# Diagonal blocks of scores in the second recurrence: placed by ScalarE in place of VectorE

### What does this kernel compute?

```
dec   = exp(where(s <= t, b[t] - b[s], -inf))              # per channel
att   = einsum('td,sd,tsd->ts', q, k, dec)                 # scores
o     = einsum('td,dv->tv', q * exp(b), state) + att @ i
state = state * exp(b_last)[:, None] + (k * exp(b_last - b))^T @ i
```

### What does the change do?

The function `blocks_placed` leaves VectorE's queue. Its copies stand in `assembled` on ScalarE, between the copies of level 5 and those of level 6. Their wait for `ac` goes with them; their wait for the outputs of the chunk before is one that `assembled` has already made.

```diff
@@ assembled(m), scalar
                         for one, two in zip(early_quarters[d], late_quarters[d]):
                             act.copy(B[d]["AT"][one, :, two], small(d, LEVELS - 2)[one])
                     for d in lanes:
+                        act.wait_ge(S["ac"][d], (m + 1) * SMALL_LEVELS)
+                        for rows in QUARTERS:
+                            last = act.copy(B[d]["AT"][rows, :, rows], B[d]["AC"][rows, :, :])
+                        last.then_inc(S["as"][d], 1)
+                    for d in lanes:
                         one, two = FIRST[d], SECOND[d]
                         act.wait_ge(S["a"][d], (m + 1) * LEVELS)
                         act.copy(B[d]["AT"][one, :, two], small(d, LEVELS - 1, W)[one]).then_inc(S["af"][d], 1)
@@ vector
-                def blocks_placed(m, d):
-                    dve.wait_ge(S["ac"][d], (m + 1) * SMALL_LEVELS)
-                    dve.wait_ge(S["o"][d], m) if m else dve.wait_ge(S["mk"][0], 5)
-                    for rows in QUARTERS:
-                        last = dve.tensor_copy(B[d]["AT"][rows, :, rows], B[d]["AC"][rows, :, :])
-                    last.then_inc(S["as"][d], 1)
@@
-                    for d in lanes:
-                        blocks_placed(m, d)
                     if m + 1 < CH:
                         for n in range(2):
                             for d in lanes:
                                 scaled(m + 1, d, n)
```

### What does the profiler show before the change?

The page is one execution under the profiler, slowest core; times in us unless marked ns, Lnnn a source line. Parts: engine busy times, 40 slices in busy tenths (PEclk is TensorE's granted clock), DMA queues, the critical chain, the costliest instruction groups (busy, mean ns, idle before and its releaser), DMA issues. The chain is left out here.

```text
span 2839.5 us, 48429 instructions
## 1 busy us (share of the span) xinstructions
PE 2726.6 (96%) x20434; PEld 2226.6 (78%) x20434; DVE 1513.2 (53%) x2273; ACT 1199.3 (42%) x1941; POOL 850.1 (30%) x476
## 2 busy tenths in 40 slices
PE   8989988999999999899989999999999999999999
PEld 6777877888888877778778888888787778888887
DVE  7565577357526475655863565364886543521120
ACT  5564665233212245645742332222545543442331
POOL 2343020024444423520200344443002224344433
PEclk9989999999999999899999999999999999999999
DMA  5102103333323331021033333232522223333322
GB/s 177 58 4 88 60 3 98 100 115 96 104 82 104 89 98 53 4 89 60 3 113 96 111 97 110 83 108 71 123 76 75 65 65 98 97 97 97 97 82 82
DMA packets 414585, 236.30 MB, mean 83 GB/s; under 512 B 24244, under 2 KB 404770, under 8 KB 413730
## 3 DMA queue, kind: packets, MB, share of 16 engines
q1 hardware_dynamic: 413490, 233.18, 28.2%
q10 hardware_dynamic: 880, 0.02, 0.0%
HBM read 226.88 MB, written 6.29 MB: 82 GB/s over the span
## 5 line engine op out<-in xcount | busy, mean ns | idle before, releaser
L2425 POOL TENSOR_TENSOR WLO<-RAW,WHI 128x1024 fp32r<-128x1024 f32 (+1 forms) x199 | 522.1, 2629 | 964.5 <-ACT WHI L2261 964.5
L146 PE MATMUL PS<-HHI,WHI 128*128 128x512 f32 x2016 | 795.8, 395 | 5.4 <-DVE WLO L3157 2.2
L147 PE MATMUL PS<-HLO,WHI 128*128 128x512 f32 x2016 | 787.2, 390 | 0.0
L148 PE MATMUL PS<-HHI,WLO 128*128 128x512 f32 x2016 | 786.7, 390 | 0.0
L146 PEld LDWEIGHTS PS<-HHI,WHI 128*128 128x128 f32 x2016 | 379.9, 188 | 98.1 <-issue 7.4
L147 PEld LDWEIGHTS PS<-HLO,WHI 128*128 128x128 f32 x2016 | 380.2, 189 | 80.3 <-issue 2.6
L148 PEld LDWEIGHTS PS<-HHI,WLO 128*128 128x128 f32 x2016 | 380.1, 189 | 79.8
L2261 ACT CAST WHI<-RAW 128x1024 fp32r<-128x1024 f32 (+1 forms) x202 | 221.7, 1102 | 508.4 <-PE PS L148 492.8
L2414 DVE TENSOR_TENSOR X<-X,PS 128x512 f32<-128x512 f32 x48 | 33.0, 688 | 334.1 <-PE PS L148 334.1
L3219 POOL TENSOR_TENSOR WLO<-RAW,WHI 128x1280 fp32r<-128x1280 f32 x31 | 91.3, 2947 | 317.7 <-ACT WHI L3102 317.7
L2397 DVE SCALAR_TENSOR_TENSOR ACC<-GP,PARS,ACC 128x512 f32<-128x512 f32 x88 | 163.0, 1853 | 3.1
(11 more groups left out here) (502 smaller groups left out, 4757.2 us busy)
## 6 DMA issues: line engine op xcount, KB each, us to landing
RAW<-in_w_up SPq DMA_DIRECT2D x88, 512.0 KB, 3.7
RAW<-in_w_mlp SPq DMA_DIRECT2D x64, 512.0 KB, 4.0
RAW<-in_w_in SPq DMA_DIRECT2D x46, 512.0 KB, 3.8
RAW<-in_w_down SPq DMA_DIRECT2D x32, 704.0 KB, 4.4
RAW<-in_w_in SPq DMA_DIRECT2D x20, 1024.0 KB, 5.0
RAW<-in_w_gate SPq DMA_DIRECT2D x32, 512.0 KB, 4.0
RAWQ<-in_w_in SPq DMA_DIRECT2D x24, 512.0 KB, 3.7
RAW<-in_w_out SPq DMA_DIRECT2D x24, 512.0 KB, 5.2
```

What stands on the lines that cost most here:

```text
L146: e.matmul(out, wh, xh, start=first and n == 0, stop=False)
L147: e.matmul(out, wh, xl, start=False, stop=False)
L148: last = e.matmul(out, wl, xh, start=False, stop=final and n == len(quads) - 1)
L2425: pool.tensor_tensor(slot(WLO, u), source(u), slot(WHI, u), ALU.subtract).then_inc(lo_s, 1)
```

### How long did it take before?

| | |
|---|---|
| median of three runs | 2848.97 us |
| the profiled execution's own time | 2841.33 us |
| its span, first to last instruction | 2839.5 us |
| TensorE (PE) busy | 96% of the span |
| VectorE (DVE) busy | 53% |
| ScalarE (ACT) busy | 42% |
| GpSimd (POOL) busy | 30% |
| mean granted TensorE clock | 0.982 |

### Did it help?

Change in run time: +0.62%.

The changed kernel took 2865.29 us as the median of four runs (2864.03 to 2868.26), the kernel before 2849.22 beside it: a ratio of 1.0062, with a 95% interval of 1.005 to 1.0075. That is 16.1 us slower. Measured a second time, beside more runs of before, it gave 1.0052 (1.0037 to 1.0068). The forecast was 2861.4 us, slower, with a range of 2854 to 2870.

What follows compares the result with a forecast made beforehand. It took TensorE to bound the handover, with ScalarE 0.4 us behind: 2.45 us of copies less slack delay six handovers by about 2.1 us, 12.4 in all, on 2848.97 giving 2861.4 us, range 2854 to 2870.

Steps and rivals of the forecast that it cites:

- What bounds the handover: Where one chunk gives way to the next, TensorE is latest, ScalarE 0.4 us behind it, VectorE has time to spare.
- The price of the copies: On ScalarE, eight 32 by 128 copies per chunk take 2.45 us, as in the first recurrence; bounds 2.10 and 2.45.
- The overlap of 93 ns: Skill page's estimate that consecutive ScalarE activations overlap by about 93 ns, making eight copies 1.7 us; weighed, not taken.
- the sum of 8 us: Total loss if the skill page's shorter 1.7 us for eight ScalarE copies held, in place of 12.5.
- VectorE's relief: Freeing VectorE of the copies gains 0.25 us in chunk 0 of each layer, 0.5 together, bounded by 0 and 0.7.
- One sign of being right: In the profile after, VectorE goes from its last `scaled` at once to the next chunk's, and waits longer for the states.
- The delays: TensorE's work after level 6 comes later by 2.15 and 2.12 us (chunk 0), 2.17 (chunk 1), 2.07 (chunk 2's next diagonal).
- The last chunk: In chunk 3 ScalarE sits idle 2.72 us before level 6, so the 2.45 us of copies fit and cost nothing.
- The sum: 12.4 us over both layers, from 6 handovers of about 2.1 us each.
- Rival C: New stalls lower TensorE's clock for outputs and states, 3.7 us more per fall; one or two falls give 2865 to 2869; 15%.
- Rival A: VectorE bounds the handover, so relieving it makes the kernel faster, by at most 29.8 us, to 2819 us; 3%.
- rival B: The delay is taken up further on, in TensorE's idle time or by VectorE: 2855 us, or 2848 to 2849 if wholly hidden; 14%.

Runs made afterwards that it cites:

- relief: Kernel before, with VectorE's 64 block copies left out and made by nobody, waits and signal kept; ratio 0.9998 (0.9988 to 1.0009).
- dummy8: Kernel before, VectorE still copying, plus eight unread 32x128 copies per chunk on ScalarE where the change puts the real ones; ratio 1.0063.
- dummy2: Kernel before, VectorE still copying, plus two unread 32x128 copies per chunk (one a lane) at the same place in ScalarE's queue; ratio 1.0017.
- half: Kernel before, with only lane 1's four block copies moved to ScalarE and lane 0's left on VectorE; ratio 1.0028.
- dummy16: Kernel before, VectorE still copying, plus 16 unread copies per chunk at the same place in ScalarE's queue; ratio 1.0162.
- last_only: Kernel before, with only the last chunk's block copies moved to ScalarE, the other three chunks' left on VectorE; ratio 0.9995 (0.9986 to 1.0004).

### Why was the prediction right, and where it was off?

**What bounds the handover** (TensorE last by 0.4 us, ScalarE right behind it, VectorE with time to spare): right. relief shows VectorE's part as nothing within 3 us, dummy8 gives the whole loss without it, and the delays of dummy2, half, dummy8 and dummy16 show the slack.

**The price of the copies**, 2.45 us for eight: measured 2.46. The row from the first recurrence was the right one to take. The Trainium skill ("VectorE: DVE Perf Modes", section "The TRN2 errata — SBUF-src ops pay a fixed extra latency per instruction") has a table by which ScalarE takes 224 cycles and one for each element from SBUF, at 1.2 GHz, an estimate of 293 ns; the trace agrees, 296 ns. The overlap of 93 ns that the prediction had weighed, and the sum of 8 us with it, did not come: start to start is 305 to 319 ns, no less than the duration. It is there in dummy2, though, where two such copies start 205 ns apart, at each of eight places. Those two work on the same 32 partitions, and the copies of the change each on others than the one before; that this makes the difference is suggested, and no run was made to test it.

**VectorE's relief**, 0.5 us in all: small as said; relief measured -0.6, -3.4 to +2.6. In the second layer the way from the first output to level 1 became 7.1 us where it was 7.4 (1399.63 to 1406.77, and 1379.37 to 1386.74), which is the 0.25 taken. One sign of being right did not come: VectorE was to go at once from its last `scaled` to the next chunk's, and it waits 3.69 us. The products cannot start before level 6 is done (it still reads the buffer that they write), so 3.7 of the 5.9 us that the copies took in the first chunk could not be used.

**The delays**, 2.15, 2.17 and 2.07 us: read as 2.2 at all six handovers, with idle times of 2.04 to 2.10. **The last chunk**, nothing: right, in last_only, and dummy16 shows that the cover is limited.

**The sum** was 12.4 us, the measured change 14.8 and 17.7, 2 to 5 us more. The term that was mis-sized is the one that took the work behind the stall as unchanged, and so put lower clock at nothing. Rival C had it: the stalls bring the clock down, at one or two handovers, 2865 to 2869 us, 15%. That is what came, in two handovers of layer one and none of layer two, and filling the stalls took 5 to 8 us off. Its price per fall was itself too high, 3.7 us where 1.7 were read at each of the two (outputs and states took 5.4 and 7.2 us where they had taken 3.7 and 5.5): the clock was back before the outputs and states were through. Two falls at its own price would be 2869; that 2865.3 was measured, C's figure for one fall, is in part luck. The right forecast would have been the sum with C in it, at the smaller price, and not the one beside the other. The prediction counted a risk that follows from its own stalls as an alternative to them.

**Rival A** 3% and **rival B** (hidden delay) 14%: neither came; nothing behind the handover took anything up.

One caution on the two profiles. Their executions took 2841.33 and 2868.26 us, 27 apart, where the medians differ by 16; the stage is 187.4 us in both layers together before and 210.2 after, 22.8 more. The profile of before is a favourable one: relief and last_only, whose times are those of before, have 194.0 and 191.7 us for the same stages. In the same way TensorE's idle time under "issue" ahead of the levels, which no view explains, is 1.1 us in layer two of the profile before and 4.9 after, but 4.5 in relief and 4.2 in last_only: a difference between executions, not of the change. A difference of two profiles alone would have overstated the loss by half.

### What carries over to other kernels?

At a handover read which engine is last and by how much, not which is busiest: VectorE was busy for 79 of 90 us and freeing it was worth nothing that could be measured, ScalarE was idle a third of the time and had 0.4 us to give at the one place where the copies were put. Work moved to an in-order queue costs its length less the slack at that place, once for every pass, and nothing where it falls into an idle time (the last chunk). And a new stall on TensorE can have a second price in clock behind it, to be added to the sum: here 2 to 5 us for six stalls of 2.1 us, and some 15 for six of 4.5.

### What was not expected of the hardware?

Work whose result nobody reads made a kernel faster: 48 matmuls in six stalls took the changed kernel from 1.0052 and 1.0062 to 1.0033, as the clock behind them stayed at 1.00. An idle time of 2.1 us was followed by a fall twice in layer one and never in layer two, in both profiles of the changed kernel; what decides between them stays open. With stalls of 4.5 us the clock fell at all six, and the time at the lower level grew to 52 us in the two stages, where the other kernels had 7 to 27.

ScalarE's copies of 32 by 128, 296 ns long, start 305 to 319 ns apart where each works on other partitions than the one before, and 205 ns apart in dummy2, where both work on the same.
